# A mixture-of-experts decoder layer: order of the experts from two small products, gate columns behind the routing tables, first turn of x moved

**Profile.** One profiled execution on the slowest core, in us unless ns is written; L12 is line 12 of the kernel. 1 busy time (PEld: TensorE's weight loads), 2 busy tenths in 40 slices (PEclk: granted clock), 3 DMA queues, 4 the chain that ended last, 5 costly groups with the idle time before them and its releaser, 6 DMA issues.

```text
span 1748.6 us, 23437 instructions
## 1 busy us (share of the span) xinstructions
PE 1626.2 (93%) x6850; PEld 1217.5 (70%) x6851; DVE 1445.5 (83%) x1695; ACT 1132.1 (65%) x1397; POOL 332.8 (19%) x314
## 2 busy tenths in 40 slices
PE   6999878998699999999999999999999999999988
PEld 5877646745367777667677777677677677777766
DVE  3499584515799999899899999899989999999974
ACT  4322465102187787778778878778778787878763
POOL 0000000000122222322322322322222231222300
PEclk9999987998699999999999999999999999999999
DMA  8202202255389999999999999999999969779421
GB/s 293 77 1 96 96 10 112 79 201 189 145 293 395 398 401 396 396 402 401 397 396 401 396 397 402 401 396 397 401 401 391 402 229 339 266 279 361 128 109 49
DMA packets 135684, 494.59 MB, mean 283 GB/s; under 512 B 7460, under 2 KB 8100, under 8 KB 135590
## 3 DMA queue, kind: packets, MB, share of 16 engines
q1 hardware_dynamic: 122870, 449.24, 65.0%
q0 software_dynamic: 12208, 42.74, 9.3%
q10 hardware_dynamic: 576, 2.23, 0.4%
HBM read 466.64 MB, written 27.53 MB: 283 GB/s over the span
## 4 chain that ended last, share of the span: by engine, by line
PE 58%; DVE 21%; issue 10%; DMA 5%; ACT 4%; POOL 1%; DVEq 0%; POOLq 0%; ACTq 0%; SPq 0%
PE ps L1578 55%; DVE UTr L1432 8%; DMA ring<-in_w_down 4%; DVE R1r L1432 3%; ACT R2r L949 2%; DVE X L1448 2%; DVE X L1443 1%; PE ps L1838 1%; PE ps L1860 1%; DVE R L1458 1%; DVE X L1453 1%; DVE Xr L1438 1%; POOL from_c L692 0%; POOL gate_c L663 0%; DVE ringr L1509 0%
## 5 line engine op out<-in xcount | busy, mean ns | idle before, releaser
L1432 DVE TENSOR_TENSOR UTr<-ring,R2r 128x1024 fp32r<-128x1024 f32 x496 | 580.3, 1218 | 48.2 <-ACT R2r L949 47.4
L949 ACT ACTIVATE R2r<-ring 128x1024 fp32r<-128x1024 f32 x496 | 506.8, 1057 | 85.7 <-PE ps L1578 65.5
L1578 PE MATMUL ps<-R2r,R4r 128*128 128x512 f32 x1200 | 405.4, 399 | 10.8 <-DVE UTr L1432 10.8
L1432 DVE TENSOR_TENSOR R1r<-ring,R1r 128x1024 fp32r<-128x1024 f32 x264 | 314.4, 1218 | 12.3 <-ACT R1r L949 9.3
L949 ACT ACTIVATE R1r<-ring 128x1024 fp32r<-128x1024 f32 x264 | 273.4, 1056 | 48.7 <-PE ps L1578 47.2
L1578 PE MATMUL ps<-UTr,R4r 128*128 128x512 f32 x744 | 292.1, 393 | 0.0
L1578 PEld LDWEIGHTS ps<-R2r,R4r 128*128 128x128 f32 x1200 | 223.6, 189 | 65.4 <-issue 12.7
L1578 PE MATMUL ps<-R1r,R4r 128*128 128x512 f32 x712 | 179.8, 399 | 0.0
L1578 PEld LDWEIGHTS ps<-UTr,R4r 128*128 128x128 f32 x744 | 140.5, 189 | 33.9 <-issue 3.8
L1578 PE MATMUL ps<-R1r,Xr 128*128 128x512 f32 x648 | 159.4, 391 | 0.0
L1578 PEld LDWEIGHTS ps<-R1r,R4r 128*128 128x128 f32 x712 | 133.7, 188 | 34.8 <-issue 7.7
(11 more groups left out here) (286 smaller groups left out, 2082.2 us busy)
## 6 DMA issues: line engine op xcount, KB each, us to landing
ring<-in_w_gate_up SPq DMA_DIRECT2D x128, 2048.0 KB, 20.2
ring<-in_w_down SPq DMA_DIRECT2D x64, 2048.0 KB, 21.1
ring<-in_w_in SPq DMA_DIRECT2D x9, 2048.0 KB, 9.0
ring<-in_w_o SPq DMA_DIRECT2D x2, 2048.0 KB, 7.7
ring<-in_w_ple_gate SPq DMA_DIRECT2D x2, 2048.0 KB, 8.9
X<-in_x SPq DMA_DIRECT2D x4, 512.0 KB, 6.8
ring<-in_w_attn_out SPq DMA_DIRECT2D x1, 2048.0 KB, 7.8
ring<-in_w_conv_out SPq DMA_DIRECT2D x1, 2048.0 KB, 7.8
```

What stands on the lines that cost most here:

```text
L949: nc.scalar.activation(w_hi[p % NB], raw_piece(p), ACT.Copy)\
L1432: nc.vector.tensor_tensor(w_lo[p % NB], raw_piece(p), w_hi[p % NB].bitcast(F32), ALU.subtract).then_inc(lo_ready, 2 if p + 1 in raw else 1)
L1578: return nc.tensor.matmul(o, a, b, start=start, stop=stop, **kw)
```

**Timings so far.**

| | before |
|---|---|
| median of three runs | 1749.49 us (1748.0 to 1752.47) |
| the profiled execution, its own time | 1750.32 us |
| span of that execution | 1748.6 us |
| mean granted TensorE clock | 0.971 |
| busy, PE / DVE / ACT / POOL | 93% / 83% / 65% / 19% |
| the first block's products begin, from the span's start | 483.03 us |

**Computes.**

```python
logits = (xt @ w_router + b_router)                # 512 x 32
top_val, top_idx = lax.top_k(logits, TOP_K)        # 4 experts a token
gates = jax.nn.softmax(top_val, axis=-1)
# the 2048 (token, expert) pairs are sorted by expert and padded to blocks of rows
# for each block, with its expert e and its rows:
xb = xt[rows]
gu = xb @ w_gu[e] + b_gu[e]
gate = jnp.minimum(gu[:, ::2], 7.0)
lin = jnp.clip(gu[:, 1::2], -7.0, 7.0)
y = ((lin + 1.0) * gate * jax.nn.sigmoid(1.702 * gate)) @ w_down[e] + b_down[e]
out = out.at[rows].add(y * gate_of_row)
```

**Patch.** The one-hot table product on TensorE is cut in two. Token and validity columns come first (120 of 180 columns); the gate's one-hots are made after them on VectorE, and the gate columns (60) are a second product, issued behind the tables. VectorE no longer compares all pairs of experts in every partition for the starts and names: it takes each expert's place and number of blocks into its own partition, makes two one-hots of 32 and 33 columns, and TensorE sums them in two small products, of which row 0 is read. The copy of the first gather's index moves from GpSimd to VectorE. The "+1" on the gate-up bias moves on VectorE from behind the order to ahead of the last two `top_of`. GpSimd's clearing of bias and selection tiles moves from behind the store of `sum_rows` to ahead of it. On TensorE, the first turn of x waits for `in_order` in place of the last down-bias addition, and ScalarE copies it out before the first bias product.

```diff
@@ -220,6 +220,9 @@
         cvec = sb("cvec", [P, CT, TAPS + 3])
         eye2 = sb("eye2", [2 * E, E])
         own = sb("own", [2 * E, 2, E])
+        place = R1[0:E, 3700:3702]
+        ranks = R1[0:E, 3712:3712 + E]
+        below = R1[0:E, 3744:3744 + E + 1]
         bounds = sb("bounds", [2 * E, 2])
         sel2 = sb("sel2", [2 * E, 2, MAXB])
         sel_tab = sb("sel_tab", [P, MAXB])
@@ -357,6 +360,10 @@
         onehots = sem("onehots")
         table = sem("table")
         in_order = sem("in_order")
+        places = sem("places")
+        order_sums = sem("order_sums")
+        gate_hots = sem("gate_hots")
+        gate_table = sem("gate_table")
         fold_ready = sem("fold_ready")
         scattered_half = sem("scattered_half")
         tables = sem("tables")
@@ -624,23 +631,21 @@
             pool.wait_ge(u_stored, 16)
             pool.wait_ge(tables, 1)
 
-            link(nc.gpsimd.tensor_copy(from_c[:, :], from_tab[:, 0:1]))
             nc.gpsimd.indirect_dma_start(out=xg, out_offset=None, in_=u_rows[:, :],
                                          in_offset=bass.IndirectOffsetOnAxis(ap=from_c[:, 0:1], axis=0))\
                 .then_inc(gathered, 16)
+
+            nc.gpsimd.memset(bgu_parts[2 * E:P, :].bitcast(F32), 0.0).then_inc(zeros_ready, 1)
+            pool.wait_ge(zeros_ready, 1)
+            nc.gpsimd.memset(sel_c[:, BT:].bitcast(F32), 0.0).then_inc(zeros_ready, 1)
+            pool.wait_ge(zeros_ready, 2)
+            nc.gpsimd.tensor_copy(sel_c[:, 0:BT], sel_tab[:, 0:1].to_broadcast([P, P])).then_inc(sel_ready, 1)
 
             pool.wait_ge(base_ready, 2 * TB)
             nc.gpsimd.dma_start(sum_rows[0:S, :].rearrange("(t q) d -> q t d", q=P), x_sb)\
                 .then_inc(sum_stored, 16)
             pool.wait_ge(in_order, 1)
             total = pool.value_load(starti[0:1, E:E + 1], min_val=1, max_val=MAXB - 1)
-            nc.gpsimd.memset(bgu_parts[2 * E:P, :].bitcast(F32), 0.0).then_inc(zeros_ready, 1)
-            pool.wait_ge(zeros_ready, 1)
-            nc.gpsimd.memset(sel_c[:, BT:].bitcast(F32), 0.0).then_inc(zeros_ready, 1)
-            pool.wait_ge(zeros_ready, 2)
-            nc.gpsimd.tensor_copy(sel_c[:, 0:BT], sel_tab[:, 0:1].to_broadcast([P, P])).then_inc(sel_ready, 1)
-
-
             pool.wait_ge(gathered, 16)
             pool.wait_ge(x_turned, 1)
             nc.gpsimd.tensor_copy(from_c[:, :], from_tab[:, 1:2]).then_inc(from_ready, 1)
@@ -930,14 +935,14 @@
                                          scale=gate_c[:, 0:1]).then_inc(y_ready, 1)
 
 
-            act.wait_ge(y_cleared, 2)
-
             def x_hi_out(b):
                 act.wait_ge(x_turned, b + 1)
                 nc.scalar.activation(x_hi, ps[:, 0:2, :].rearrange("p a (k n) -> p (a k) n", n=BT), ACT.Copy)\
                     .then_inc(x_hi_ready, 1)
 
+            act.wait_ge(bgu_split, 1)
             x_hi_out(0)
+            act.wait_ge(y_cleared, 2)
             act.wait_ge(in_order, 1)
 
             def hi(b, e, raw, *pieces_of):
@@ -1255,6 +1260,9 @@
                 link(nc.vector.reciprocal(rr[:, t:t + 1], rs[:, t:t + 1]))
                 nc.vector.scalar_tensor_tensor(u_tok[:, t, :], x_sb[:, t, :], rr[:, t:t + 1], gB[1][:, :],
                                                ALU.mult, ALU.mult).then_inc(normed, 1)
+            dve.wait_ge(bgu_in, 32)
+            bgu_lin = bgu.rearrange("p (n g) -> p g n", g=2)[:, 1, :]
+            nc.vector.tensor_scalar(bgu_lin, bgu_lin, 1.0, None, ALU.add).then_inc(bgu_plus, 1)
             top_of(TB - 2)
             top_of(TB - 1)
             dve.wait_ge(gexp, 1)
@@ -1336,16 +1344,23 @@
                 link(nc.vector.tensor_tensor(oh_j[:, :, :, hs].rearrange("p t k j -> p (t k) j"),
                                              iota[:, hs].unsqueeze(1).to_broadcast([P, nj, HB]),
                                              rowf[:, 2 + a, :].unsqueeze(2).to_broadcast([P, nj, HB]), ALU.is_equal))
-            link(nc.vector.tensor_tensor(oh_r[:, :, :, 2, :].rearrange("p t k b -> p (t k) b"),
+            link(nc.vector.tensor_tensor(oh_r[:, :, :, 1, :].rearrange("p t k b -> p (t k) b"),
                                          iota[:, 0:MAXB].unsqueeze(1).to_broadcast([P, nj, MAXB]),
                                          rowf[:, 1, :].unsqueeze(2).to_broadcast([P, nj, MAXB]), ALU.is_equal))
-            link(nc.vector.tensor_tensor(oh_r[:, :, :, 1, :].rearrange("p t k b -> p (t k) b"),
-                                         oh_r[:, :, :, 2, :].rearrange("p t k b -> p (t k) b"),
-                                         gate[:, :, :].rearrange("p t k -> p (t k)").unsqueeze(2)
-                                         .to_broadcast([P, nj, MAXB]), ALU.mult))
             for t in range(TB):
-                nc.vector.tensor_scalar(oh_r[:, t, :, 0, :], oh_r[:, t, :, 2, :], tokid[:, t:t + 1], None, ALU.mult)\
+                nc.vector.tensor_scalar(oh_r[:, t, :, 0, :], oh_r[:, t, :, 1, :], tokid[:, t:t + 1], None, ALU.mult)\
                     .then_inc(onehots, 1)
+
+
+            for a, v in enumerate((pos, nblk)):
+                link(nc.vector.tensor_tensor(own[0:E, a, :], v[0:E, :], eye2[0:E, :], ALU.mult))
+            link(nc.vector.tensor_reduce(place, own[0:E, :, :], AX_X, ALU.add))
+            nc.vector.tensor_scalar(ranks, iota[0:E, 0:E], place[:, 0:1], None, ALU.is_equal).then_inc(places, 1)
+            nc.vector.tensor_scalar(below, iota[0:E, 0:E + 1], place[:, 0:1], None, ALU.is_gt).then_inc(places, 1)
+            nc.vector.tensor_tensor(oh_r[:, :, :, 2, :].rearrange("p t k b -> p (t k) b"),
+                                    oh_r[:, :, :, 1, :].rearrange("p t k b -> p (t k) b"),
+                                    gate[:, :, :].rearrange("p t k -> p (t k)").unsqueeze(2)
+                                    .to_broadcast([P, nj, MAXB]), ALU.mult).then_inc(gate_hots, 1)
 
             for t in range(TB):
                 link(nc.vector.tensor_tensor(eqs[:, t], eq[:, t],
@@ -1366,35 +1381,29 @@
             dve.wait_ge(table, 1)
             tab = ps[0:BT, 7, 0:3 * MAXB].rearrange("p (a b) -> p a b", a=3)
             link(nc.vector.tensor_copy(tabf[:, 0, :], tab[:, 0, :]))
-            link(nc.vector.tensor_copy(gate_tab[:, 1:], tab[:, 1, :]))
-            link(nc.vector.memset(gate_tab[:, 0:1], 0.0))
             link(nc.vector.tensor_copy(to_tab[:, 0:1], spare[:, :]))
-            link(nc.vector.tensor_scalar(inval, tab[:, 2, :], -1.0, 1.0, ALU.mult, ALU.add))
+            link(nc.vector.tensor_scalar(inval, tab[:, 1, :], -1.0, 1.0, ALU.mult, ALU.add))
             link(nc.vector.scalar_tensor_tensor(tabf[:, 1, :], inval, spare[:, 0:1], tabf[:, 0, :],
                                                 ALU.mult, ALU.add))
             link(nc.vector.memset(from_tab[:, MAXB:], 0))
             link(nc.vector.tensor_copy(from_tab[:, 0:MAXB], tabf[:, 0, :]))
+            link(nc.vector.tensor_copy(from_c[:, :], from_tab[:, 0:1]))
             nc.vector.tensor_copy(to_tab[:, 1:], tabf[:, 1, :]).then_inc(tables, 1)
 
 
-            link(nc.vector.tensor_tensor(ahead, pos.unsqueeze(1).to_broadcast([P, E + 1, E]),
-                                         iota[:, 0:E + 1].unsqueeze(2).to_broadcast([P, E + 1, E]), ALU.is_lt))
-            link(nc.vector.tensor_tensor(ahead, ahead, nblk[:, :].unsqueeze(1).to_broadcast([P, E + 1, E]), ALU.mult))
-            link(nc.vector.tensor_reduce(startp, ahead, AX_X, ALU.add))
-            link(nc.vector.tensor_copy(starti[:, :], startp))
-            link(nc.vector.scalar_tensor_tensor(packf, startp[:, 1:E:2], 128.0, startp[:, 0:E:2], ALU.mult, ALU.add))
-            link(nc.vector.scalar_tensor_tensor(packf, startp[:, 2:E + 1:2], 16384.0, packf, ALU.mult, ALU.add))
-            link(nc.vector.tensor_copy(packi[:, :], packf))
-            link(nc.vector.tensor_tensor(pairs, pos.unsqueeze(1).to_broadcast([P, E, E]),
-                                         iota[:, 0:E].unsqueeze(2).to_broadcast([P, E, E]), ALU.is_equal))
-            link(nc.vector.tensor_tensor(pairs, pairs, iota[:, 0:E].unsqueeze(1).to_broadcast([P, E, E]), ALU.mult))
-            link(nc.vector.tensor_reduce(eidf, pairs, AX_X, ALU.add))
-            nc.vector.tensor_copy(eidi[:, :], eidf).then_inc(in_order, 1)
-
-
-            dve.wait_ge(bgu_in, 32)
-            bgu_lin = bgu.rearrange("p (n g) -> p g n", g=2)[:, 1, :]
-            nc.vector.tensor_scalar(bgu_lin, bgu_lin, 1.0, None, ALU.add).then_inc(bgu_plus, 1)
+            dve.wait_ge(order_sums, 1)
+            first_block, expert_at = ps[0:1, 0, 0:E + 1], ps[0:1, 0, 64:64 + E]
+            link(nc.vector.tensor_copy(startp[0:1, :], first_block))
+            link(nc.vector.tensor_copy(starti[0:1, :], startp[0:1, :]))
+            link(nc.vector.scalar_tensor_tensor(packf[0:1, :], startp[0:1, 1:E:2], 128.0, startp[0:1, 0:E:2],
+                                                ALU.mult, ALU.add))
```

(23 more changed lines are left out.)

**Outcome.** Run time stayed within half a per cent, up by 0.22%.

The kernel takes 1753.16 us (median of 19 runs, 1749.73 to 1758.78) after the change, and 1748.87 us before it (19 runs beside them): the ratio is 1.0022, 95% interval 1.0015 to 1.003, so the kernel is 0.22%, or some 3.8 us, slower (the medians themselves differ by 4.3 us). The profiled execution after has a span of 1751.1 us, with a mean granted clock of 0.971.

What follows compares the result with a forecast made beforehand. The eighth down-bias addition, at 472.5 us before, was taken as the bound: tables near 452.9, sums from 459 to 471, addition near 471.6. That gains about 1 us, giving 1748.5 us, range 1743.0 to 1753.0.

Steps and rivals of the forecast that it cites:

- What bounds the stretch: Before the loop: the eighth down-bias addition, at 472.5 us before, starts the 7.07 us store; the loop shifts by the same.
- Tables earlier by 1.9 us: One-hot table product: with 120 columns for 180 and gate one-hots moved, tables come near 452.9 us for 454.8.
- Behind the tables TensorE's work counts, and the order chain no longer: Behind the tables: about 1 us of copies replaces VectorE's 8.6 us; all eight sums now stand behind the gate columns.
- From the tables to the first sum: TensorE: gate columns of 3.7 to 7 us, then turn of the gates and copy; sums begin at 458 to 462 us.
- some two at full and six at half, 11.9 us: Eight down-bias sums over 32 rows on TensorE: they don't raise the clock and run from 459 to 471 us.
- way to the slower side: Clock at half from the gate columns on: sums run 461.5 to 475 us, kernel about 1752.5 us; no separate chance given.
- may cost some tenths: Store of sum_rows: the second gather comes closer to it and may lengthen the stretch by some tenths of a us.
- The range, 1743.0 to 1753.0: Whole kernel, around 1748.5 us; chances: faster by over 0.3% 0.17, within 0.3% 0.76, slower by over 0.3% 0.07.
- With the clock full throughout, a gain of 6 to 7 us: Down-bias sums on TensorE: at full clock they would end at 465 us, gaining 6 to 7 us; no separate chance given.

**Why the prediction was wrong.**

The forecast was a gain of about 1 us, within 0.3%; the change cost 0.22% (0.15 to 0.30%). The main cause: the gate columns were put on TensorE ahead of the eight down-bias sums, and the store that the loop waits for needs all eight. TensorE idled 3.9 us in front of the gate columns, its clock fell to 1.2 GHz about 1.2 us into them, and the rest of them and every sum ran at half rate. Counted from VectorE's second read of the router's logits, ahead of the changed code, the last sum's addition ended at 66.0 us in place of 63.5. With the gate columns put back into the table product, and all else of the change kept, it ended at 56.6 us and the kernel took 1742.87 us against 1749.3. Of these 9.4 us, 6.1 are the earlier start of the sums and 3.2 their faster clock (10.78 us for 14.02).

- **What bounds the stretch: right.** The forecast said that the change is worth what it moves the eighth addition, as the store and the first split follow it. In the two profiled executions the addition moved by 2.5 us and the loop's start by 3.4, with 0.9 us from the store; the kernel is 3.8 us slower by the ratio (0.22%).
- **Tables earlier by 1.9 us: right.** They came 2.2 us earlier, 43.5 us behind that read of the logits in place of 45.7.
- **Behind the tables TensorE's work counts, and the order chain no longer: right.** The order was known 4.1 us earlier, but TensorE was not through. In the kernel before with only the gate columns split off, and its long order chain, the eighth addition ended at 65.9 us, and the kernel took 1752.53 us against 1749.3.
- **From the tables to the first sum: 6.1 us forecast, 7.7 measured.** The gate columns took 6.09 us and the turn of the gates 1.06, at a clock that fell in the gate columns. With TensorE kept busy in the gap ahead they took 3.78 and 0.60 us.
- **The step that failed: "some two at full and six at half, 11.9 us".** All eight sums ran at half, 14.0 us. The forecast had the right reason, that sums over 32 rows do not raise the clock, but let them begin at a full clock, although the gap and the narrow gate columns stood in front. That is the same case that it named as its way to the slower side and put at about 1752.5 us. These two terms, 1.6 and 2.1 us, less 0.3 us on the tables, are the whole 3.4 us between the forecast place of the eighth addition (62.5 us behind that read of the logits) and the measured one.
- **The second gather "may cost some tenths": mis-sized.** It cost 0.9 us: the store took 7.97 us for 7.07. With GpSimd's clearing put back behind the store, so that the gather is issued 3.7 us behind the store's start in place of 2.3, the store took 7.07 again.
- **The range, 1743.0 to 1753.0, ended just below the time.** The case that came true had been taken for an outer one. Yet in all four profiles with this order of work and the gap left empty, the clock was at 0.50 when the first sum began.
- **With the clock full throughout, a gain of 6 to 7 us: right for the stretch.** With four useless products in the gap and the sums over 128 rows, the clock stayed full and the eighth addition ended 7.0 us earlier than in the kernel before; the kernel took 8.1 us less.

The kernel before already had such a fall, and it shows what the change took away. There a gap of 3.73 us stood in front of the one table product of 180 columns (445.93 to 452.76 us). The clock fell to 0.50 inside that product, came back inside it, and the first four sums began at 1.00. Its windows (stretch; busy of PE, PEld, DVE, ACT, POOL; granted clock; DMA share; GB/s):

```profile
448.00:450.00 2.00, 2.00 (x8) 2.00 (x8) 1.68 (x9) 0.00 (x0) 0.00 (x0) 0.50 1.04 424
450.00:452.00 2.00, 2.00 (x13) 2.00 (x12) 0.02 (x1) 0.00 (x0) 0.00 (x0) 0.81 0.31 117
452.00:454.00 2.00, 1.32 (x10) 0.96 (x10) 0.93 (x6) 0.59 (x1) 0.00 (x0) 1.00 0.00 0
```

The gate columns, 60 wide, did not bring it back: in three kernels they ran at 0.50 from their start to their end, 7.08 us. Whether their width alone makes this difference was not tested.

What the clock did can be shown apart from the order of the work. Four useless products in the gap gave 1746.79 us against 1749.3; the sums taken over 128 rows gave 1749.52 against 1749.73; both together 1741.68 against 1749.73. A row of the Trainium skill (TensorE: Matmul & The Clock Gate, Why this matters for your kernels) says that a single product over 32 rows takes as long as one over 128: the runs agree, with 0.86 us for a sum of either kind at the full clock.

**What to carry to other kernels.**

Before work is taken off one engine's chain and put on another that works in order, look at what stands behind it there: a small product placed ahead of sums that a store waits for is paid in full, and the chain that it shortens can vanish behind it. With the gate columns back in the table product, the same short order chain and the rest of the change gained 6.4 us. TensorE's time for small products is not a constant: price a sparse stretch at both clocks, and ask for each piece what TensorE did just before it. Where few rows are used anyway, zero rows that fill up a product can pay by the clock alone: here they took the sums from 14.02 us to 8.60.

**What the runs showed that was not expected.**

- The clock fell while TensorE had no idle time at all. With the gap filled, it was busy 5.00 of 5.00 us in 32-row sums when the granted clock went from 1.00 to 0.50, and four sums of 0.86 us were followed by four of 1.70. With the sums over 128 rows, each as long at the same clock, it stayed at 1.00 to the last sum; with those sums and the gap left empty it even rose from half within them. The Trainium skill (TensorE: Matmul & The Clock Gate, What's actually happening) has the clock set by "how busy the PE has been recently". If busy meant only the time in products, the 32-row sums would have kept it; the measurement decides that it does not.
- A store of 2048 KB to memory took 7.91 to 7.97 us in the five profiles where a gather of GpSimd's was issued 2.3 us behind it, and 7.07 to 7.10 us in the three where that came 3.7 us behind.
- The same code ahead of the change brought VectorE to its second read of the logits at 405.57, 409.08 and 411.05 us (kernel after, kernel before, and the kernel after with four useless products in the gap), with the granted clock in 300 to 320 us at 1.00, 0.90 and 0.85. That is why the change is measured from that read, and the medians from many runs.
- The executions compared also differ inside the loop. GpSimd is held for 7.1 to 7.9 us five or six times in a profile, mostly 137 us apart; the hold shown here, in the kernel after, kept the gate column back, and the piece of the loop up to 1432 us was 2.3 us longer than before. The profile of before has no hold there; its last of five is at 1261.97 us. Holds fall at other times in the other profiles too, and no run here shows that the change moved them; what causes them stays open.

```profile
1398.24 7.12 POOL L668 COPY gate_c<-gate_tab 128x1 f32 x1
...
1405.40 1.26 ACT L934 ACTIVATE R<-ps,gate_c 128x512 f32<-128x512 f32 x2 [2.88 <-POOL gate_c L668]
```
